# Input weight scalings, their loads and x tiles asked for in another order, in the projection stage of a hybrid decoder layer

### Which function is being tuned?

```python
xn = rms_norm(x, mix_norm_g)
proj = xn @ w_in                                   # (B,S,3072)
q, k, v, u = jnp.split(proj, [Q_W, Q_W + KV_W, Q_W + 2 * KV_W], axis=-1)
q = rope_partial(rms_norm(q, q_norm_g), cos, sin) * (HEAD_DIM ** -0.5)
k = rope_partial(rms_norm(k, k_norm_g), cos, sin)
...
pooled = pool_mixer(u, pool_w, pool_scale)
```

### What was edited?

The Sin table is loaded by a small activation of its own, and half 0 is scaled ahead of the sines; half 1 comes after them on ScalarE and after tile 0's Gram step on VectorE. Halves 2 and 3 are scaled in tile 2 instead of after tile 3, halves 4 to 7 in tiles 6, 8, 9 and 10 instead of 8, 9, 11 and 12, halves 8 and 9 in tiles 13 and 15 instead of 16; 10 and 11 stay in tile 16. Loads of halves 8 to 11 are issued in tiles 7, 9, 10 and 11 instead of 9, 10, 12 and 13. The load of x for tiles 12 to 15 is issued in tile 5 instead of 4, tile 16 alone in tile 10, tiles 17 to 19 in tile 14 (all four in tile 8 before), tiles 20 to 23 in tile 17 instead of 15. In tile 3 the transposes come after the four v units; in tile 4 the key copy of tile 3 comes ahead of the Gram step on VectorE; the product of pool weights moves from tile 15 into tile 16.

```diff
 W_ORDER = (0, 1, 3, 4, 5, 2)
-X_LOADS = ((0, 1), (1, 1), (2, 2), (4, 2), (6, 2)) + tuple((4 * b, 4) for b in range(2, 8))
+X_LOADS = ((0, 1), (1, 1), (2, 2), (4, 2), (6, 2), (8, 4), (12, 4), (16, 1), (17, 3)) + tuple((4 * b, 4) for b in range(5, 8))
 XB_OF = (2, 1, 0, 2, 1, 0, 1, 0)
...
 
-        S0, RR, EP, SQ, RQ = 0, 32, 64, 96, 160
+        S0, RR, EP, SQ, RQ, TAB = 0, 32, 64, 96, 160, 224
 
...
                     pe_unit(t, "v", T)
-                if T >= 2:
-                    pe_trs(t, T - 2)
                 if T == 3:
...
                         pe_unit(t, "v", tv)
+                if T >= 2:
+                    pe_trs(t, T - 2)
             for T in range(16, 32):
...
             a3 = ap2(ang, 0, [[16, 32], [1, 16]])
+            a.wait_ge(v_eps, 1)
+            a.activation(out=st(TAB, 0), in_=col(C_EPS), func=AF.Sin)
+            act_wsc(a, 0)
             a.wait_ge(v_ang, 11)
...
             a.activation(out=cosT, in_=ang2, func=AF.Sin).then_inc(a_sin, 1)
-            a.wait_ge(d_cols, 16)
-            act_wsc(a, 0)
             act_wsc(a, 1)
...
                     act_v(a, T - 1)
+                if T == 2:
+                    act_wsc(a, 2)
                 act_sq(a, "k", T)
+                if T == 2:
+                    act_wsc(a, 3)
                 act_rq(a, T)
                 if T == 3:
-                    act_wsc(a, 2)
-                    act_wsc(a, 3)
                     for tv in range(3):
                         act_v(a, tv)
-                n = {8: 4, 9: 5, 11: 6, 12: 7}.get(T)
+                n = {6: 4, 8: 5, 9: 6, 10: 7, 13: 8, 15: 9}.get(T)
                 if n is not None:
                     act_wsc(a, n)
-                n = {3: 4, 4: 5, 5: 6, 6: 7, 9: 8, 10: 9, 12: 10, 13: 11}.get(T)
+                n = {3: 4, 4: 5, 5: 6, 6: 7, 7: 8, 9: 9, 10: 10, 11: 11}.get(T)
                 if n is not None:
...
                 act_sq(a, "q0", T)
-                if T == 16:
-                    act_wsc(a, 8)
-                    act_wsc(a, 9)
                 if 16 <= T - 1 < 28:
...
             v.tensor_tensor(out=ang, in0=ang, in1=kf, op=ALU.add).then_inc(v_ang, 1)
+            dve_wsc(v, 0)
             v.wait_ge(v_ang, 11)
...
             v.tensor_tensor(out=ang2, in0=ang2, in1=kf, op=ALU.add).then_inc(v_ang, 1)
-            dve_wsc(v, 0)
-            dve_wsc(v, 1)
             v.tensor_scalar(out=col(C_CQS), in0=col(C_CQ), scalar1=SC, scalar2=None, op0=ALU.mult).then_inc(v_cqs, 1)
...
             for T in range(16):
+                if T == 4:
+                    dve_qs(v, 3)
                 dve_gram(v, T)
-                if T >= 1:
+                if T == 0:
+                    dve_wsc(v, 1)
+                if T == 2:
+                    dve_wsc(v, 2)
+                if T >= 1 and T != 4:
                     dve_qs(v, T - 1)
...
                 dve_ssq(v, "k", T)
-                if T == 3:
-                    dve_wsc(v, 2)
+                if T == 2:
                     dve_wsc(v, 3)
-                n = {8: 4, 9: 5, 11: 6, 12: 7}.get(T)
+                n = {6: 4, 8: 5, 9: 6, 10: 7, 13: 8, 15: 9}.get(T)
                 if n is not None:
                     dve_wsc(v, n)
-                if T == 15:
-                    v.wait_ge(d_psc, 16)
-                    v.wait_ge(d_pwf, 16)
-                    v.tensor_tensor(out=poolw, in0=pwf, in1=psc, op=ALU.mult).then_inc(v_poolw, 1)
             for T in range(16, 32):
...
                 dve_ssq(v, "q0", T)
-                if T == 16:
-                    dve_wsc(v, 8)
-                    dve_wsc(v, 9)
                 dve_ssq(v, "q1", T)
...
                     dve_wsc(v, 11)
+                    v.wait_ge(d_psc, 16)
+                    v.wait_ge(d_pwf, 16)
+                    v.tensor_tensor(out=poolw, in0=pwf, in1=psc, op=ALU.mult).then_inc(v_poolw, 1)
                 if T < 29:
...
                     pool_rope(g, T - 1)
-                if T == 4:
+                if T == 5:
                     pool_load_x(g, 6)
-                if T == 8:
+                if T == 10:
                     pool_load_x(g, 7)
-                if T == 15:
+                if T == 14:
                     pool_load_x(g, 8)
             for T in range(16, 32):
-                if T in (20, 24):
-                    pool_load_x(g, T // 4 + 4)
+                if T in (17, 20, 24):
+                    pool_load_x(g, T // 4 + 5)
                 pool_rope(g, 15 if T == 16 else pair_no("k", T - 1))
...
```

### What does the profiler show before the change?

The page is one execution under the profiler, slowest core; times in us unless marked ns, Lnnn a source line. Parts: engine busy times, 40 slices in busy tenths (PEclk is TensorE's granted clock), DMA queues, the critical chain, the costliest instruction groups (busy, mean ns, idle before and its releaser), DMA issues.

```text
span 1005.0 us, 16848 instructions; the slowest of 8 cores (997.0 to 1005.0 us)
## 1 busy us (share of the span) xinstructions
PE 946.9 (94%) x5536; PEld 473.3 (47%) x5640; DVE 424.0 (42%) x915; ACT 421.2 (42%) x801; POOL 127.7 (13%) x206
## 2 busy tenths in 40 slices
PE   4799899999988989999989999999999999999998
PEld 2354455555557764444434444444444444444443
DVE  5366666666755645455665211211133122111111
ACT  3455666666668873567885111112110111111000
POOL 3132243333320010000000000010000000010000
PEclk9999999999999999999999999999999999999999
DMA  9899434142159859101300544466585245548461
GB/s 223 149 223 238 101 78 95 54 96 62 50 130 230 231 197 206 38 1 16 69 1 2 83 67 65 80 97 113 111 126 120 45 82 84 84 65 135 93 135 56
DMA packets 68036, 103.77 MB, mean 103 GB/s; under 512 B 28400, under 2 KB 39408, under 8 KB 65776
## 3 DMA queue, kind: packets, MB, share of 16 engines
q0 software_dynamic: 29216, 55.19, 34.0%
q1 hardware_dynamic: 37152, 38.95, 12.8%
q10 hardware_dynamic: 1584, 8.54, 2.7%
HBM read 141.08 MB, written 12.58 MB: 153 GB/s over the span
## 4 chain that ended last, share of the span: by engine, by line
PE 84%; DVE 5%; issue 5%; ACT 4%; DMA 1%; ACTq 0%; DVEq 0%; SPq 0%
PE psall L333 20%; PE psall L819 15%; PE psall L561 15%; PE psall L549 15%; PE psall L447 4%; PE psall L414 2%; PE psall L488 2%; PE psall L396 2%; PE psall L424 2%; PE psall L528 2%; PE psall L352 2%; DVE arena L1324 1%; PE psall L432 1%; DMA arena<-pool_w_t 1%; PE psall L504 1%
## 5 line engine op out<-in xcount | busy, mean ns | idle before, releaser
L333 PE MATMUL psall<-arena 128*128 128x512 bf16 x1001 | 234.7, 386 | 20.4 <-ACT arena L832 11.5
L561 PE MATMUL psall<-arena 128*128 128x512 bf16 x691 | 165.2, 379 | 0.7
L549 PE MATMUL psall<-arena 128*128 128x512 bf16 x689 | 165.0, 379 | 0.8
L333 PEld LDWEIGHTS psall<-arena 128*128 128x128 bf16 x1032 | 98.6, 99 | 130.2 <-issue 26.7
L1372 DVE TENSOR_TENSOR arena<-arena,psall 128x512 bf16<-128x512 f32 x88 | 60.5, 688 | 234.6 <-PE psall L561 231.6
L1014 ACT ACTIVATE arena<-psall 128x512 f32<-128x512 f32 x88 | 52.5, 597 | 246.3 <-PE psall L549 246.3
L819 PE MATMUL psall<-arena 128*128 128x512 bf16 x690 | 151.9, 379 | 0.7
L561 PEld LDWEIGHTS psall<-arena 128*128 128x128 bf16 x704 | 68.7, 98 | 83.2
L819 PEld LDWEIGHTS psall<-arena 128*128 128x128 bf16 x704 | 68.7, 98 | 83.2
L549 PEld LDWEIGHTS psall<-arena 128*128 128x128 bf16 x704 | 68.7, 98 | 83.3
L1275 DVE SCALAR_TENSOR_TENSOR arena<-psall,arena 128x128 bf16<-128x128 f32 x320 | 87.1, 343 | 19.8 <-ACT arena L894 19.6
(11 more groups left out here) (121 smaller groups left out, 921.7 us busy)
## 6 DMA issues: line engine op xcount, KB each, us to landing
arena<-w_gu_t POOLq DMA_DIRECT2D x22, 1024.0 KB, 8.6
arena<-w_d_t POOLq DMA_DIRECT2D x8, 1408.0 KB, 18.5
arena<-w_in_t ACTq DMA_DIRECT2D x8, 1024.0 KB, 9.4
arena<-xr SPq DMA_DIRECT2D x4, 2048.0 KB, 16.1
outT<-arena SPq DMA_DIRECT2D x32, 256.0 KB, 3.7
arena<-xo SPq DMA_DIRECT2D x14, 512.0 KB, 4.1
arena<-xt POOLq DMA_DIRECT2D x6, 1024.0 KB, 13.3
arena<-w_in_t POOLq DMA_DIRECT2D x4, 1024.0 KB, 14.3
```

The costliest lines, as they stand in the source:

```text
L333: mm = t.matmul(psb[i % NB], lhsT=xs(T, kc), rhs=wch[c][:, kc * 512:(kc + 1) * 512], start=kc == 0, stop=kc == 7)
L549: mm = t.matmul(psb[gb], lhsT=wgu[w % 2][:, kc * 512 + fl * 128: kc * 512 + fl * 128 + 128], rhs=hnh[t2][:, kc * 512:(kc + 1) * 512], star ...
L561: mm = t.matmul(psb[ub], lhsT=wgu[w % 2][:, kc * 512 + 256 + fl * 128: kc * 512 + 256 + fl * 128 + 128], rhs=hnh[t2][:, kc * 512:(kc + 1) ...
```

### How fast was the old version?

| what | value |
|---|---|
| time, median of 3 runs | 1003.27 us (1003.17 to 1004.27) |
| the profiled execution's own time, and the span of its slowest core | 1006.62 us, 1005.0 us |
| TensorE busy | 946.9 us, 94% of the span |
| VectorE, ScalarE, GpSimd busy | 424.0, 421.2, 127.7 us |
| TensorE busy in 20 to 30, 30 to 40, 40 to 50 us | 7.98, 7.44, 7.58 us |
| the chain of waits at 90.83 us | 7.12 us of the load of `pool_w_t` |

### Faster or slower?

Run time stayed within half a per cent, down by 0.32%.

The changed kernel takes 1001.13 us (median of 20 runs) against 1004.39 us of the kernel before on the same chips; the ratio is 0.9968, with a 95% interval of 0.9958 to 0.9977. It is faster by about 3 us, and 9.5 us were forecast.

A forecast was written before the change was run, and what follows sets the result against it. TensorE, 94% busy, was taken to set the time, losing up to about 115 us only to late weight halves and late-freed PSUM buffers. 1003.3 - 4.5 (first stretch) - 5 (second) = 993.8 us, range 989.5 to 998.5.

The forecast's parts named there:

- later stages follow TensorE: Everything after the two early stretches: the gain there should carry to the end, 1003.3 - 4.5 - 5 = 993.8 us.
- The two waits: TensorE's 3.95 us before the v units, mostly taken back, and its 4.4 us for VectorE's scaling, taken away.
- first stretch: Start through tile 4: earlier scaling of halves 0, 2 and 3 gives about 5 us, 0.5 us lost in tile 4.
- the wait in tile 4: Before tile 4's k unit: 2.42 us becomes about 3 us through a longer VectorE chain, so 0.5 us is lost.
- The second stretch: Halves 8 and 9 scaled in tiles 13 and 15: 4.4 us wait and about 1.8 us at lower clock go, net 5.
- The 1 us put back for tile 16's query copies: Tile 16: scaling halves 10 and 11 and the pool weights still delay the query copies, 1 us off the gain.
- The strongest way to slower: Halves 2 and 3 land late, stalling tile 2; longer chain and tile 16's copies return the rest: near 1006 us, slower 0.04.

### Why was the prediction wrong?

The forecast was 993.8 us, 9.5 us off the kernel before, with a range of 989.5 to 998.5; the kernel takes 1001.13 us. The direction was right, the size was not.

**The step that failed** is the one that let the gain pass on to the end: later stages follow TensorE, so the gain should carry, 1003.3 - 4.5 - 5. The two waits were counted as removed, and nothing was put down for what the loads that are asked for sooner do to other transfers. The load of weight half 8 went from tile 9 to tile 7 (58 us instead of 70 on core 0), into a stretch where the DMA engines were already full (0.97 before, 0.99 after, 48 to 76 us). There it shares them with the small stores that take v to memory. The store of tile 5 took 24.4 us where the longest took 9.8 us before on that core, its staging buffer (one of four) was not free for tile 9's v, and ScalarE stood still for 7.70 us in the middle of its list. TensorE lost 6.52 us and ran the matmuls behind it at the lower clock: eight Gram matmuls in 1.01 us instead of 0.61, sixteen others in 5.19 instead of 3.62, another 2.0 us.

**This is the main cause, and three runs show it.** With eight v buffers instead of four and all else as changed, the stores were as late (up to 27.9 us), ScalarE waited for none, and the ratio went from 0.9968 to 0.9923. The same eight buffers in the kernel before gave 1.0014, so they bring nothing by themselves. With half 8 alone asked for in tile 9 again, tile 5's store took 15.0 to 16.6 us, ScalarE no longer waited for it, and the ratio was 0.9917. Half 8 is not the only load that can do this: with x of tiles 12 to 15 asked for in tile 4 again, the kernel took 0.9981 of the time before, because ScalarE then waited up to 10.2 us for stores of earlier tiles, on five cores before half 8 was even asked for.

**Without that wait the forecast's sum comes out where the two stretches end.** The first pooling matmul (tile 16's, done in tile 17) lies behind both. The times are in us, over the cores of one execution each:

| kernel | start of the first pooling matmul: median, range | from there to the end |
|---|---|---|
| before | 116.5, 115.0 to 117.7 | 881.2 to 887.9 |
| changed, cores 1 to 5 | 107.0, 105.3 to 109.1 | 881.1 to 882.8 |
| changed, cores 0, 6, 7 | 114.9, 114.7 to 115.5 | 881.9 to 884.6 |
| changed, eight v buffers | 106.9, 106.4 to 109.1 | 881.1 to 886.9 |
| changed, half 8 in tile 9 | 107.6, 104.6 to 109.1 | 880.4 to 886.3 |

With eight buffers the median core is 9.6 us ahead there, with half 8 later 8.9 us, where 9.5 us were forecast. In part that is luck: the first stretch gave more than its term and the second less, as shown below.

**Why a wait on some cores takes the whole time.** The profiled execution had three of eight cores with a wait of 6.0 to 7.7 us on ScalarE, five with 1.6 to 2.4. Cores 3 and 4 ended at 986.4 and 986.6 us, the three others between 996.8 and 1000.0. The metric takes the slowest, so a wait that meets three cores of eight counts as if all had it. Core 0 reached the first pooling matmul at 115.5 us and core 3 at 105.3: 10.2 us, of which the longer wait makes 5.8 (6.52 less 0.75), the clock behind it 2.0, the clock behind the wait in tile 4 1.7, and the rest is from before tile 4. They ended 13.6 us apart; the other 3.4 us come behind the projection's first tiles, where cores differ by several us in the kernel before too.

**The first stretch was right, and a little small.** Scaling halves 2 and 3 in tile 2 was to give 5 us back and lose 0.5 to a longer wait in tile 4, since the copy of transposes 1 now stands behind the v units. Tile 4's k unit started 5.2 us sooner on the median core, 43.6 us before and 38.4 after (on core 3 5.9 us, 43.17 and 37.27), against 4.5. The wait in tile 4 was forecast at about 3 us and measured 2.97 on core 0.

**The second stretch was right in kind, and a little large.** Scaling halves 8 and 9 earlier was to give 5 us net: a wait of 4.4 us, 1.8 us at the lower clock, less 1 us. Core 3 lost its 3.30 us wait for that scaling and the 1.36 us that the eight matmuls behind it took longer (3.25 against 1.89 us), and paid 0.75 us for the store: 3.9 us. The 4.4 us were the longest such wait of the eight cores (2.7 to 4.4). The 1 us put back for tile 16's query copies was not needed; the wait for them is 0.48 us before and after.

**The strongest way to slower was the wrong one.** It had halves 2 and 3 land so late that ScalarE and VectorE stand still in tile 2. TensorE waited 0.57 to 1.33 us for them on the eight cores. A load that comes late for its own reader was considered, a load that makes another's transfer late was not.

**The DMA queues.** The weight halves were issued from ScalarE and the v stores from SyncE, and one more load on the one made a store on the other later: tile 5's took 18.3 to 24.4 us with it and 15.0 to 16.6 without. The Trainium skill states in "DMA: Bandwidth & Descriptors", section "Issuing engines are not separate DMA queues", that DMAs from the scalar, sync and gpsimd engines run on the same 16 DMA engines and interleave, whichever engine started them. The runs agree.

**What stays open.** With half 8 later or with eight buffers the kernel takes about 996 us, not 993.8. Both intervals (0.9893 to 0.9940, 0.9905 to 0.9940) still hold the forecast's 0.9906, so whether anything is missing is not shown. Their cores spread over 7 to 8 us in the profiled executions, as those of the kernel before do, and more of that arises behind the first pooling matmul than ahead of it (table above); why was not traced. Why tile 5's store took 15 us and more even without half 8's early load, against 5.8 to 12.9 us before, was not separated by a run: the loads of halves 4 to 7 and of x come at other times relative to the stores than before.

### What carries over to other kernels?

Before a load is moved forward, look at the DMA share of the stretch it moves into, and at who else has a transfer there. Where the share is near 1.0, as here (0.97), something else can land later, and what is paid for is the transfer with the least slack: here a store behind a ring of four buffers with 16.8 us from issue to need. A wait inside an engine's ordered list stops what stands behind it, so a store that is not needed for long should have a ring deep enough that nobody waits for it, or the load should be asked for no sooner than its reader needs. On eight cores read all of them: a core that gained 11 us says nothing of the slowest. And where a repair "changes nothing", look whether it is still the same wait: putting x back replaced one late store by another.

### What was not expected of the hardware?

A 128 KB store took 24.4 us from issue to landing while four loads of 1 MB and one of x were under way, against a median of 5.9 us on the same core. The three stores behind it, issued at 56.2, 60.0 and 64.5 us, took 21.4, 18.1 and 14.2 us, so that four stores issued over 13 us landed within 3 us of each other (75.8 to 78.7 us).

An idle TensorE of nearly the same length did not always end at the same clock. After 2.97 us idle in tile 4, sixteen 128x512 matmuls took 3.61 us on cores 1 and 3, but 4.89 to 5.30 us on cores 0, 5, 6 and 7. Before, after 2.21 us idle, they took 3.61 us on cores 0, 3 and 7, but 5.21 to 5.30 us on cores 1, 5 and 6. Core 1 before and core 3 after:

```profile
44.90 5.30 PE L333 MATMUL psall<-arena 128*128 128x512 bf16 x16 [2.21 <-DVE arena L1275]
```

```profile
37.27 3.61 PE L333 MATMUL psall<-arena 128*128 128x512 bf16 x16 [2.97 <-DVE arena L1275]
```

So the longer chain in tile 4 cost 0.8 us by its wait; where the clock fell, that cost up to 1.7 us more, but it fell behind the shorter wait as well, and these rows do not show that the longer one is to blame.
